# A padded input matrix cleared in two halves, its turns reordered, and an opening with products of ones

**Profiler page.** The page is one execution under the profiler, slowest core; times in us unless marked ns, Lnnn a source line. Parts: engine busy times, 40 slices in busy tenths (PEclk is TensorE's granted clock), DMA queues, the critical chain, the costliest instruction groups (busy, mean ns, idle before and its releaser), DMA issues.

```text
span 3042.5 us, 46018 instructions
## 1 busy us (share of the span) xinstructions
PE 2973.4 (98%) x17935; PEld 2473.3 (81%) x17935; DVE 1797.8 (59%) x2046; ACT 1381.6 (45%) x1900; POOL 363.8 (12%) x421
## 2 busy tenths in 40 slices
PE   9999999999999997999999999999999999998899
PEld 7888788878888886888888888888888887878787
DVE  5555557655765666555555555556544666665765
ACT  5555444343443446444434444444544445550244
POOL 2000010980000766200000000000000000000000
PEclk9999999999999997999999999999999999999999
DMA  6555476765666886556656565655666667560264
GB/s 233 173 167 173 147 217 196 238 208 195 193 201 225 240 263 180 163 193 211 188 190 190 190 188 187 194 186 186 188 184 194 183 201 239 186 204 6 98 222 166
DMA packets 300807, 576.83 MB, mean 190 GB/s; under 512 B 21417, under 2 KB 40105, under 8 KB 298945
## 3 DMA queue, kind: packets, MB, share of 16 engines
q1 hardware_dynamic: 284400, 521.27, 54.1%
q0 software_dynamic: 10992, 43.07, 4.9%
q10 hardware_dynamic: 5218, 9.68, 0.9%
HBM read 546.18 MB, written 21.50 MB: 187 GB/s over the span
## 4 chain that ended last, share of the span: by engine, by line
PE 89%; POOL 5%; DVE 3%; ACT 2%; issue 1%; DMA 0%; ACTq 0%; DVEq 0%; POOLq 0%; SPq 0%
PE acc L961 26%; PE acc L968 25%; PE acc L962 25%; PE tp L976 2%; PE acc L1675 1%; PE acc L1682 1%; PE acc L1676 1%; POOL sb_t L756 1%; PE tp L1585 1%; POOL gA L758 1%; POOL gA L757 1%; PE acc L1583 1%; PE wk L1261 1%; DMA raw<-in_mlp_w_dram 0%; PE acc L1276 0%
## 5 line engine op out<-in xcount | busy, mean ns | idle before, releaser
L2418 DVE TENSOR_TENSOR wL<-raw,wH 128x1024 fp32r<-128x1024 f32 (+1 forms) x968 | 1201.9, 1250 | 1098.8 <-ACT wH L1740 1096.9
L1740 ACT CAST wH<-raw 128x1024 fp32r<-128x1024 f32 (+1 forms) x968 | 1009.5, 1046 | 1378.5 <-PE acc L968 1206.8
L961 PE MATMUL acc<-wH,xH 128*128 128x512 f32 (+1 forms) x2208 | 868.0, 394 | 0.1
L962 PE MATMUL acc<-wH,xL 128*128 128x512 f32 (+1 forms) x2208 | 857.0, 389 | 0.0
L968 PE MATMUL acc<-wL,xH 128*128 128x512 f32 (+1 forms) x2208 | 588.5, 388 | 5.8 <-DVE wL L2418 5.7
L961 PE MATMUL acc<-wH,hH 128*128 128x512 f32 x1472 | 576.3, 392 | 1.9 <-DVE hL L2473 1.9
L962 PE MATMUL acc<-wH,hL 128*128 128x512 f32 x1472 | 573.6, 390 | 0.0
L961 PEld LDWEIGHTS acc<-wH,xH 128*128 128x128 f32 x2208 | 416.0, 188 | 89.4 <-issue 3.8
L968 PEld LDWEIGHTS acc<-wL,xH 128*128 128x128 f32 x2208 | 413.4, 188 | 92.3 <-DVE wL L2418 6.7
L962 PEld LDWEIGHTS acc<-wH,xL 128*128 128x128 f32 x2208 | 416.2, 188 | 83.1 <-issue 0.5
L968 PE MATMUL acc<-wL,hH 128*128 128x512 f32 x1472 | 394.2, 390 | 0.0
(11 more groups left out here) (512 smaller groups left out, 2303.6 us busy)
## 6 DMA issues: line engine op xcount, KB each, us to landing
raw<-in_mlp_w_dram SPq DMA_DIRECT2D x512, 512.0 KB, 3.8
raw<-in_w_in_dram SPq DMA_DIRECT2D x192, 512.0 KB, 3.9
raw<-in_a_w_in_dram SPq DMA_DIRECT2D x96, 512.0 KB, 3.9
raw<-in_b_w_glu_dram SPq DMA_DIRECT2D x64, 512.0 KB, 3.5
raw<-in_a_w_out_dram SPq DMA_DIRECT2D x32, 512.0 KB, 3.7
raw<-in_w_out_dram SPq DMA_DIRECT2D x32, 512.0 KB, 4.3
raw<-in_w_proj_fox_dram SPq DMA_DIRECT2D x16, 512.0 KB, 5.6
raw<-in_w_proj_rwkv_dram SPq DMA_DIRECT2D x16, 512.0 KB, 4.8
```

Source lines behind the costliest of these rows:

```text
L961: nc.tensor.matmul(bank, aH[:, k, rows], wH[:, j % SPLIT, u, 0:n], start=k == 0, stop=False)
L962: nc.tensor.matmul(bank, aL[:, k, rows], wH[:, j % SPLIT, u, 0:n], start=False, stop=False)
L1740: nc.scalar.copy(wH[:, j % SPLIT, :, 0:n], raw[:, j % RAW, :, 0:n]).then_inc(high_done, 1)
L2418: nc.vector.tensor_tensor(wL[:, j % SPLIT, :, 0:n], raw[:, j % RAW, :, 0:n], wH[:, j % SPLIT, :, 0:n].bitcast(F32), ALU.subtract).then_inc ...
```

**Starting point.**

| | before |
|---|---|
| time, median of 3 | 3037.21 us (3036.79 to 3040.31) |
| profiled execution, its own time | 3044.26 us |
| profiled execution, span | 3042.5 us |
| PE busy (matmul) | 2973.4 us, 98% of the span |
| DVE, ACT, POOL busy | 59%, 45%, 12% |
| chain that ended last | PE 89%, POOL 5%, DVE 3%, ACT 2% |
| moved by DMA | 576.83 MB, mean 190 GB/s |

**Reference program.**

```python
for i in range(DEPTH):                       # DEPTH = 2
    h = rmsnorm(x, norm_mix[i])
    mix = diff_attention(h, ...) if i == 0 else s5_mixer(h, ...)
    x = x + mix
    x = x + sqrelu_mlp(rmsnorm(x, norm_mlp[i]), mlp_w1[i], mlp_w2[i])
x = rmsnorm(x, norm_final)
return second_block(x, ...)                  # one hybrid layer, final norm
```

```python
bb_re = coef_re[..., None] * br - coef_im[..., None] * bim
bb_im = coef_re[..., None] * bim + coef_im[..., None] * br
bu_re = jnp.einsum('sgc,gpc->sgp', u_s, bb_re)
bu_im = jnp.einsum('sgc,gpc->sgp', u_s, bb_im)
_, _, x_re, x_im = lax.associative_scan(_scan_combine, (a_seq_re, a_seq_im, bu_re, bu_im), axis=0)
y = jnp.einsum('sgp,gcp->sgc', x_re, cr) - jnp.einsum('sgp,gcp->sgc', x_im, ci)
```

**Modification.** POOL clears the half of bpad that the powers do not overlap before it makes them, and the other half at the end as before. The scratch of the powers moves to another place in memory, so that the high half is free. The eight turns of the input matrices go in the order 2, 3, 6, 7, 0, 1, 4, 5, in which the first four write only the high half. In the opening PE multiplies ones by ones while it waits for the gain and for the input; only the first quarter of the gain is spread by a product, and the other three come by broadcasting DMAs.

```diff
+S5_HIGH = 72 + 1
+S5_TURNED = S5_HIGH + 54
+S5_CHOSEN = S5_TURNED + 7
...
+        half_order = (2, 3, 6, 7, 0, 1, 4, 5)
-        ptmp = at("mix", 8, "ptmp", [P, 2, 2 * S5_PAIRS * 4])
-        epow = at("mix", 12, "epow", [P, 2, 2, S5_PAIRS])
+        ptmp = at("mix", 32, "ptmp", [P, 2, 2 * S5_PAIRS * 4])
+        epow = at("mix", 44, "epow", [P, 2, 2, S5_PAIRS])
...
@@ SP, opening
+                if q:
+                    sp.dma_start(gain[:, cols], I["norm_mix"][0:1, cols].broadcast_to([P, NW])).then_inc(gain_first[q], 16)
@@ POOL
+            nc.gpsimd.memset(ones[:], 1.0).then_inc(ones_set, 1)
...
-                mlink(nc.gpsimd.memset(ones[:], 1.0))
...
+                link(nc.gpsimd.memset(bpad[:, S5_HP:], 0.0))
+                assert n[0] == S5_HIGH
...
                 pool.dma_start(p_dram, powr[:]).then_inc(powr_out, 16)
-                link(nc.gpsimd.memset(bpad[:, S5_HP:], 0.0))
@@ PE, opening
+            def warm(n):
+                for _ in range(n):
+                    nc.tensor.matmul(acc[1][0][:, 0:P], ones[:], ones[:], start=True, stop=True)
+
+            pe.wait_ge(ones_set, 1)
+            warm(6)
+            pe.wait_ge(gain_first[0], 16)
+            nc.tensor.matmul(wk[0][:].rearrange("p a s -> p (a s)"), ones[0:1], gain[0:1, 0:NW],
+                             start=True, stop=True).then_inc(gain_spread, 1)
+            warm(4)
             pe.wait_ge(const_b, 3)
             lead_begins()
...
             def first_input(j):
-                if j == 0:
-                    spread_gain(0)
-                    spread_gain(1)
                 if j < QT:
                     lead_turn(j)
                 if j == 0:
-                    spread_gain(2)
-                    spread_gain(3)
+                    warm(6)
@@ PE, slots 10 to 13
-                    for n in range(2 * (c - 10), 2 * (c - 10) + 2):
+                    for n in half_order[2 * (c - 10):2 * (c - 10) + 2]:
                         turned(n, bT)
@@ ACT, opening
-            act.dma_start(gain[0:1], I["norm_mix"][0:1]).then_inc(gain_first, 16)
+            act.dma_start(gain[0:1, 0:NW], I["norm_mix"][0:1, 0:NW]).then_inc(gain_first[0], 16)
@@ DVE, opening
+                if q:
+                    dve.wait_ge(gain_first[q], 16)
+                    lead_gain(q)
+                else:
+                    dve.wait_ge(gain_spread, 1)
+                    for m in range(MT):
+                        nc.vector.tensor_tensor(xn[:, m, 0:NW], X[:, m, 0:NW], wk[0][:].rearrange("p a s -> p (a s)"),
+                                                ALU.mult).then_inc(xn_done, 1)
@@ DVE, slots 10 to 13
-                dve.wait_ge(s5_pool, S5_CLEAR)
+                dve.wait_ge(s5_pool, S5_HIGH if b < 4 else S5_CLEAR)
                 dve.wait_ge(s5_turn, b + 10)
-                turned_matrices(b, lambda half, s0, r, g: bpad[half, s0:s0 + 16, r, g], 1.0)
+                turned_matrices(half_order[b], lambda half, s0, r, g: bpad[half, s0:s0 + 16, r, g], 1.0)
```

More of the change, by code:

```diff
@@ L80 @@
 S5_BASE = S5_STEPS + 6
-S5_TURNED = 72 + 54
-S5_CHOSEN = S5_TURNED + 8
+S5_HIGH = 72 + 1
+S5_TURNED = S5_HIGH + 54
+S5_CHOSEN = S5_TURNED + 7
 S5_CLEAR = S5_CHOSEN + 1
@@ L85 @@
 S5_KERNELS = [S5_BASE + 28, S5_BASE + 56]
-MASK_STEPS = 61
+MASK_STEPS = 60
 SECOND_FILL = 12 + 4 + 8 * FB + 8 + 8 * FB
@@ L443, in build @@
         acc_free = sem("acc_free")
-        gain_first = sem("gain_first")
+        gain_first = [sem(f"gain_first{q}") for q in range(QT)]
         gain_spread = sem("gain_spread")
+        ones_set = sem("ones_set")
         gain_in = sem("gain_in")
```

**Outcome.** The edit hardly moved the run time (-0.17%).

The changed kernel takes 3031.76 us (median of 20 runs, 3025.19 to 3039.38) against 3037.47 us (20 runs, 3030.88 to 3040.31): a ratio of 0.9983, 95% interval 0.9977 to 0.9989. That is about 5 us faster, half of what was forecast. The profiled execution took 3032.23 us, with a span of 3030.5 us.

The account below looks back on a forecast made before the run. TensorE, busy 98% of the span, was taken to bound the kernel, so only its waits and slow clock could be won back: 8.2 (clearing) + 2.3 (opening) = 10.5 us, so 3026.7 us, range 3022.5 to 3031.5.

Parts of the forecast that it names:

- the opening: Start of the kernel: products of ones and fewer gain products ahead of the first unit were to win 2.3 us.
- the wait at the clearing: First MLP: clearing the high half before the powers was to win 8.2 us of TensorE's waiting and half clock.
- an opening that slips: Strongest opposing case, first half: opening 3 us later behind products of ones and broadcasts; 3040 us; slower given 0.03.
- a wait that merely moves: Same opposing case (3040 us): VectorE's wait moves to the transposes or low half's clear, still starving TensorE; slower given 0.03.
- up to 1.8 us for the clock: Opening: products of ones from about 1.2 us raise the clock before the first twelve products, which took 4.6 against 2.8.
- about 1 us for the start: Opening: two gain products less ahead of the first unit give perhaps another 1 us.
- three broadcasts on a busy DMA: Opening: three broadcasts add 0.8 MB to a busy DMA, an estimated cost of 2 us, mostly hidden.
- as forecast (5.9): Opening: six products of ones push the first gain product to end near 5.9, about where it did.

**Why the prediction was wrong.**

**Main cause of the measured outcome.** The change won about as much as expected at its two places and lost a good half of it at a third that it does not touch. Means of the traces: the opening became 3.9 us shorter (53.8 to 49.9), the clearing's chunks 7.1 us shorter (99.6 to 92.5), and the chunks around TensorE's one jump back 6.7 us longer (43.7 to 50.4). The sum, 4.3 us, agrees with what was timed within its interval (ratio 0.9983, 3.3 to 7.0 us). A further 4 us, by which the S5 stage is shorter in the mean of the kernels with the new clearing, would take the sum out of it; that stage varies by 6.8 us among the three kernels that have the whole change alike. The loss comes from 51 instructions that the opening adds to TensorE ahead of its loop. They put the loop's start 13 instructions before the end of a 256-instruction block; at the jump TensorE runs five products, then stands 3.58 us until the next block is loaded, and goes on at half clock. With only idle waits added to move the loop on by 64 instructions, the changed kernel took 3026.55 us instead of 3031.76; with the kernel before moved to the same start, and nothing else, it took 3040.89 us instead of 3037.6. These timed differences, 5.2 and 3.3 us, are below the 6.7 us of the traces: that the place of the loop makes the loss is shown, its size only to a few us.

**The step that failed** is the sum itself: 8.2 us for the wait at the clearing and 2.3 us for the opening were taken as all that the change does, 10.5 us. The instructions that the opening adds to TensorE were put at nothing, without a reason: the sum has no term for what more instructions do to a program that jumps back. That term was -6.7 us in the traces. The kernel that has both parts and no gap is 11.1 us faster than the kernel before, so the two terms together were close to right. That closeness is partly luck, as one was too large and the other too small. Of the risks that were named, an opening that slips and a wait that merely moves, neither came.

**The wait at the clearing: right in kind, read from a long sample.** The wait, in which VectorE could not copy into the padded matrix before GpSimd's late clear, was priced at 8.2 us, 5.7 of waiting and 2.5 of half clock. The copies did start early and no wait came in its place. But the wait in that one profile was long: in the four traces with the old clearing it was 5.72, 5.76, 3.85 and 3.62 us. GpSimd's chain ahead of it varies. Of fourteen instructions of one shape that write `epow`, three took over 1 us in the two traces with the long waits, and one did in the other two; why was not tested. Two rows of the kernel before read

```profile
633.88 1.41 POOL L784 TENSOR_TENSOR epow<-ptmp 128x64 f32<-128x64 f32 x1
...
643.06 0.32 POOL L784 TENSOR_TENSOR epow<-ptmp 128x64 f32<-128x64 f32 x1
```

So the gain in these chunks was 5.5 to 8.7 us by the kernel compared, 7.1 in the mean.

**The opening: right, sized too small.** 2.3 us were forecast for starting earlier and at full clock, 3.9 came. The forecast allowed up to 1.8 us for the clock and about 1 us for the start, and took something off for three broadcasts on a busy DMA. The pace gave what was allowed: from the first product to the second quarter's transposes it took 4.66 us before and 2.85 after, 1.8 us less. The start was undersized: the first product came 1.76 us earlier (12.86 to 11.10). Together the transposes came 3.6 us earlier. The gain product ended at 6.0, as forecast (5.9), and the 0.8 MB of broadcasts cost nothing that shows.

**The range** of 3022.5 to 3031.5 held the time of the changed kernel without the gap, and missed the measured one by 0.3 us, because it allowed for errors of the two terms and not for a third. The measured gain, 0.17%, lies within the 0.2% to which the prediction gave a chance of 0.10.

**What to carry to other kernels.**

A loop on TensorE has a place as well as a body: when instructions are added or removed anywhere ahead of it, look at its jump in the trace before crediting or blaming the change, and time it also with the loop moved on by idle waits. In this case a loop of 1,725 instructions stayed loaded where it lay in seven blocks of 256 and was loaded again where it lay in eight, and a start just behind a block's end gave it the seven. And a wait that is priced from one profile is one sample: here the same wait was 3.6 to 5.8 us.

**What the runs showed of the hardware.**

The end of the block can be placed. With starts of the loop at instruction 17,049, 17,086 and 17,100 the longest gaps at the jump were 0.12 to 0.24, 1.74, and 3.30 to 3.58 us; with 17,118 and 17,164 there was none. With a start at 17,086 TensorE ran 27 instructions of the loop before it stopped, and with 17,100 it ran 13, so both stops lie at the same instruction number, about 17,113, where a block ends.

At this jump the first block of the target cost little and the second much. In the changed kernel one block was loaded between 1745 and 1753.6 us, before the jump's first product at 1753.78; the next one was loaded between 1753.6 and 1758.7, in the gap. From the DMA view of the changed kernel for 1753.6 to 1758.7 us:

```profile
q1 hardware_dynamic: 524, 1.03, 71.9%
q8 instruction: 1, 0.02, 1.2%
```

The Trainium skill, "Runtime: NRT & Kernel Launch", section "Instruction fetch mechanics", says that instructions come in 16 KiB blocks of 256 by a DMA queue that the sequencer drives, and that a taken branch to a block outside of what is held forces a load and a stall. The blocks (16.4 KB a packet) agree with this case. The stall agrees in kind, but most of it (3.58 of 4.26 us) was here for the block behind the target's. The same section gives TensorE a memory of 2048 instructions and also speaks of a window of two blocks. The loop that lay in seven blocks and loaded none at its jump shows that TensorE held more than two; the loop that lay in eight blocks, 2048 instructions, was loaded again.

The gap of 3.58 us in TensorE's stream was followed by a stretch at the lower of its two clock levels (1.2 and 2.4 GHz), with a mean granted clock of 0.57 and 0.58 in the two windows shown. That cost about 2.4 us more: the 6.7 us of the stage less the two gaps of 0.68 and 3.58 us. The gap of 1.74 us was not followed by one (1.00).
